# Two token blocks in one pass: mixers and selection products of blocks 2 and 3 beside the gathers of block 1

## The chip, the core and the metric

The kernel runs on one core of a Trainium2 chip. The number that counts is the device time in microseconds. Before the change it is 3224.82 us, the median of three runs from 3224.18 to 3225.63.

The engines are TensorE (PE, its weight loads PEld), VectorE (DVE), ScalarE (ACT), GpSimd (POOL) and SyncE (SP). SP and POOL issue the transfers here.

## What is computed

A backbone of two layers over 512 latent tokens and 256 context tokens, of width 1024, in float32. Layer 0 is an even layer: differential attention with four heads beside a spatial-gating branch. Layer 1 is a Conformer convolution. Each is followed by a PEER feed-forward part, which looks up 128 experts for each token. Cut to what matters:

```python
# layer 0, for a block of 128 tokens
h = modulate(x, sh1, sc1)                        # RMS norm, scale, shift
q, k, v, u, vg = split(h @ w_in)                 # q, u, vg are needed per block
o = (softmax(q0 k0) - lam * softmax(q1 k1)) @ v  # per head
x = x + g1 * (concat(norm(o), u * gate(vg)) @ w_out)
# every layer
h = modulate(x, sh2, sc2)
s = (h @ wq) . keys                              # 16 lists of 128 scores
idx, g = 16 best of the 16 x 16 sums, per head   # 8 heads: 128 experts per token
act = gelu(w_down[idx] . h)
x = x + g2 * sum(g * act * w_up[idx])
```

## The kernel before

The tokens stand in four blocks of 128. The feed-forward part is the bulk: for each block and layer 128 "gathers", each of which brings one expert row of 8 KB to each of the 128 partitions (1.049 MB). POOL issues them (L852) into a ring of eight slots. For each one, DVE forms the dot product (L1500, `dots`), ACT makes the gelu, the share and a diagonal (L1127 to L1129), and PE adds the weighted row into PSUM (L1798, eight matmul records in the trace, four in the built program). PE's products count up `slots_free`, and POOL waits on it before it fills the slot again.

Everything else of a layer is cut into phases of "stages" and placed between the gathers of an earlier block. So while the experts of block 1 are gathered, the kernel computes the layer-0 mixer of block 2 and the selection of its experts. The stages are `norm` (4 phases, 3 without a way back), `heads` (Q), `gating`, `attend` (23 phases), `project` and `select`. `select` has matmul phases (`linear`: a half of a 1024x512 product with a WQ chunk; `scores`: products with the keys), and its last 20 phases are the ranking on DVE.

`Plan.beside` sets the order. Each phase has a cost; the phases are spread so that the sum of costs rises evenly over 116 of a block's 128 gathers in layer 0:

```python
while at < len(phases) and spent + phases[at][2] / 2 < total * (i + 1) / (SLOTS_PER_BLOCK - AHEAD[layer]):
```

With more cost in a block, the phases stand closer. PE runs this order. The other engines run the order of `Plan.later`, in which each phase comes two gathers later (`LOOK`), so that ACT and DVE do not wait for PE with gathers behind them. Each engine works through its own list in order: an operation that waits holds all gathers behind it.

An attention head is a chain over three engines: PE scores (L1691), DVE peaks (L1316), ACT exponentials (L1034, with a table load, and another back for the gelu at L1127), DVE combine (L1325), PE turn (L1536), ACT copy, PE output (L1707). At the end come squares, root and scaling, the projection (L1550, four pieces) and the update of x (L1354, L1356). Three PSUM banks are handed round among the tiles.

The weights stand in HBM in chunks of 2 MB. SP loads them (L791) into two buffers in the order of their first use; the load into a buffer waits until the last product on the chunk before is done. Keys are loaded apart, in halves of 512 KB (L784). A block's mixer needs five chunks (Q, VG, U, two of the output), its selection four WQ chunks and, in layer 0, two key loads, and the pointwise stage of a pair of blocks (`conv_in`) four.

## Time and profile before

| | |
|---|---|
| median of three runs | 3224.82 us |
| span of the profiled execution | 3226.1 us |
| PE busy | 2352.4 us (73%) |
| DVE busy | 2215.5 us (69%) |
| ACT busy | 1284.6 us (40%) |
| moved by DMA | 1286.05 MB, mean 399 GB/s |

The profile is of one execution, which is 1.3 us over the median. Busy PE is not PE at its peak, since matmuls are pipelined. The gathers run from about 270 us to the end: eight blocks, four in layer 0 and four in layer 1. The blocks end at the update of x in `finish` (L1518).

### The profile page before, as it was taken

The page shows a single profiled execution, that of the slowest core. Times are in us where ns is not written, and L with a number is a line of the kernel's source. Part 1 is how long each engine was busy: PE and PEld are TensorE (multiplying, and loading weights), DVE is VectorE, ACT ScalarE, POOL GpSimd, SP SyncE. Part 2 cuts the span into 40 slices and gives each one's busy share as a digit, 9 for nine tenths or more (in the row PEclk, how much of TensorE's full clock was granted, in tenths as well). Part 3 has the DMA queues.
Part 4 walks back from the last instruction along what each step waited for, and adds up shares of the span by engine and source line. Part 5 has one row for each costly group of instructions (what it writes and reads, how often), then busy time and mean ns, then how long its engine had stood idle before and what let it go on. Part 6 is the DMA issues. An engine that isn't in the chain of part 4 may idle for free.

```text
span 3226.1 us, 38561 instructions
## 1 busy us (share of the span) xinstructions
PE 2352.4 (73%) x13032; PEld 919.0 (28%) x13032; DVE 2215.5 (69%) x5652; ACT 1284.6 (40%) x3707; POOL 1194.8 (37%) x1076
## 2 busy tenths in 40 slices
PE   6997778576775878876685796956686667867776
PEld 2335225122341235431151251511143112511110
DVE  2325875866568655869849968599948996795444
ACT  3223463345434553533434534333343433443333
POOL 1102343433334342335433434335433453344332
PEclk9998789688887888887797796967688667966666
DMA  8778999999999999999999999999999999999998
GB/s 333 260 300 344 415 375 423 410 398 406 410 422 414 418 401 421 391 422 410 419 404 416 401 418 420 392 404 397 421 399 421 405 421 391 421 399 422 421 421 357
DMA packets 169766, 1286.05 MB, mean 399 GB/s; under 512 B 19552, under 2 KB 20448, under 8 KB 23392
## 3 DMA queue, kind: packets, MB, share of 16 engines
q0 software_dynamic: 154368, 1124.14, 85.4%
q1 hardware_dynamic: 15200, 159.45, 11.9%
q8 instruction: 102, 1.67, 0.2%
q14 instruction: 96, 0.79, 0.1%
HBM read 1281.42 MB, written 2.10 MB: 398 GB/s over the span
## 4 chain that ended last, share of the span: by engine, by line
DMA 33%; PE 31%; DVE 20%; ACT 8%; issue 7%; POOL 1%; DVEq 0%; SPq 0%; ACTq 0%; POOLq 0%
DMA ring<-in_experts,expert 32%; PE psum L1798 11%; DVE ring L1500 8%; PE psum L1564 7%; PE psum L1578 4%; PE psum L1744 4%; DVE arena L1391 2%; PE psum L1536 1%; PE psum L1595 1%; ACT shares_of L1128 1%; ACT diag L1129 1%; DVE arena L1419 1%; PE psum L1550 1%; ACT acts L1127 1%; ACT L1127 1%
## 5 line engine op out<-in xcount | busy, mean ns | idle before, releaser
L1798 PE MATMUL psum<-ring,diag 64*64 64x512 f32 x8192 | 1430.3, 805 | 746.7 <-ACT diag L1129 739.8
L852 POOL DMA_INDIRECT ring<-in_experts,expert x1024 | 1169.0, 1142 | 1807.0 <-PE psum L1798 1666.0
L1500 DVE CUSTOM_DVE_ANT_0 ring<-ring,h 128x1024 f32<-128x1024 f32 x1024 | 1230.9, 1223 | 530.3 <-DMA ring<-in_experts,expert 499.9
L1127 ACT ACTIVATE acts<-dots 128x1 f32<-128x1 f32 x1024 | 206.7, 202 | 1475.0 <-DVE dots L1500 1431.4
L1798 PEld LDWEIGHTS psum<-ring,diag 64*64 64x64 f32 x8192 | 286.4, 162 | 1719.5 <-ACT diag L1129 1519.6
L1129 ACT ACTIVATE diag<-ident_half,shares_of 128x64 f32<-128x64 f32 x1024 | 356.4, 348 | 33.3
L1128 ACT ACTIVATE shares_of<-acts,gate 128x1 f32<-128x1 f32 x1024 | 302.0, 295 | 33.3
L1391 DVE SCALAR_TENSOR_TENSOR arena<-kept,taps,arena 128x128 f32<-128x128 f32 x960 | 262.6, 345 | 0.1
L1578 PEld LDWEIGHTS psum<-arena,weights 128*128 128x128 f32 x2048 | 234.2, 192 | 48.9 <-issue 47.0
L1578 PE MATMUL psum<-arena,weights 128*128 128x128 f32 x2048 | 245.7, 278 | 0.1
L878 ACT ACTIVATE arena<-psum 128x512 f32<-128x512 f32 (+1 forms) x105 | 65.5, 624 | 206.0 <-PE psum L1578 119.6
L1564 PE MATMUL psum<-weights,arena 128*128 128x512 f32 x272 | 135.5, 644 | 4.7 <-ACTq L962 4.7
L1744 PE MATMUL psum<-arena,weights 128*128 128x256 f32 x512 | 119.1, 386 | 0.4 <-ACTq L962 0.4
L1564 PE MATMUL psum<-weights,ring 128*128 128x512 f32 x240 | 112.2, 612 | 3.7 <-ACTq L917 3.7
L1536 PE MATMUL psum<-ident,arena 128*128 128x128 f32 x464 | 81.2, 328 | 35.4 <-DVEq L1396 8.1
L1744 PEld LDWEIGHTS psum<-arena,weights 128*128 128x128 f32 x512 | 94.6, 190 | 38.6 <-issue 24.4
L1127 ACT ACT_TABLE_LOAD x78 | 100.1, 1283 | 6.0 <-ACT arena L1034 2.0
L833 POOL DMA_DIRECT2D ring<-in_chunks x46 | 24.5, 535 | 198.4 <-PE psum L1595 167.8
L1536 PEld LDWEIGHTS psum<-ident,arena 128*128 128x128 f32 x464 | 64.0, 168 | 101.5 <-issue 50.1
L1316 DVE TENSOR_REDUCE peak<-psum 128x1 f32<-128x768 f32 x32 | 30.5, 952 | 80.6 <-PE psum L1691 80.4
L1500 DVE DVE_READ_ACCUMULATOR2_ANT dots<- 128x1 f32 x1024 | 84.1, 82 | 0.0
L1564 PEld LDWEIGHTS psum<-weights,arena 128*128 128x128 f32 x272 | 53.3, 207 | 86.4 <-issue 80.0
(166 smaller groups left out, 1519.3 us busy)
## 6 DMA issues: line engine op xcount, KB each, us to landing
weights<-in_chunks SPq DMA_DIRECT2D x70, 2048.0 KB
ring<-in_chunks POOLq DMA_DIRECT2D x46, 1024.0 KB, 7.2
ring<-in_experts,expert POOLq DMA_INDIRECT x1024
arena<-in_chunks SPq DMA_DIRECT2D x10, 512.0 KB
x<-in_x SPq DMA_DIRECT2D x1, 2048.0 KB, 19.8
kept<-in_chunks POOLq DMA_DIRECT2D x2, 1024.0 KB, 19.9
out_x<-x SPq DMA_DIRECT2D x4, 512.0 KB
ring<-in_ctx SPq DMA_DIRECT2D x1, 1024.0 KB, 9.6
```

Source lines behind the costliest of these rows:

```text
L852: pool.indirect_dma_start(out=ring[:, k, :], out_offset=None, in_=table, in_offset=bass.IndirectOffsetOnAxis(ap=expert[:, s.b % 2, n:n + 1 ...
L878: step(act.activation(dst, src, ACT.Copy))
L1127: step(act.activation(acts[:, k:k + 1], dots[:, k:k + 1], ACT.Gelu))
L1128: step(act.activation(shares_of[:, k:k + 1], acts[:, k:k + 1], ACT.Copy, scale=gate[:, s.b % 2, n:n + 1]))
L1129: act.activation(diag[:, k, :], ident_half[:], ACT.Copy, scale=shares_of[:, k:k + 1]).then_inc(diag_ready, 1)
L1391: dve.scalar_tensor_tensor(out=acc[:, k, :], in0=z_t[:, k, w + s.b * P:w + (s.b + 1) * P], scalar=taps[:, k, w:w + 1], in1=acc[:, k, :], o ...
L1500: dve.tensor_tensor_reduce(out=ring[:, k, 0:D], in0=ring[:, k, 0:D], in1=h2[:, s.b % 2, :], scale=1.0, scalar=0.0, op0=ALU.mult, op1=ALU.a ...
L1536: ins = pe.transpose(psum[:, t.bank, k * P:(k + 1) * P], src[:, k * P:(k + 1) * P], ident[:])
L1564: ins = pe.matmul(dst, left[:, k, :], buffers[c.buf][:, k, :], start=k == 0 and begin, stop=k == KD - 1, skip_group_check=not begin)
L1578: ins = pe.matmul(dst, buffers[c.buf][:, k, g * P:(g + 1) * P], right[:, k, :], start=k == 0, stop=k == KD - 1)
L1744: ins = pe.matmul(psum[:, t.bank, 2 * g * P:2 * (g + 1) * P], buffers[c.buf][:, k, g * P:(g + 1) * P], h_pair[:, k, :], start=k == 0, stop ...
L1798: pe.matmul(ffn_out[rows_out, r * COLS:(r + 1) * COLS], diag[rows_in, k, :], ring[rows_in, k, D + n * COLS:D + (n + 1) * COLS], start=Fals ...
```

## The change

Before, block 1's gathers carry the mixer and the selection of token block 2, and block 2's gathers carry those of token block 3 and the pointwise stage of blocks 0 and 1 for layer 1. After, block 1's gathers carry the mixers of token blocks 2 and 3 and the selection products of both, with the ranking of block 2. Block 2's gathers carry the norm and ranking of block 3, from scores that were kept (`late_scores`), and the pointwise stage.

A stage of block 3 is the "twin" of block 2's and reads the same chunks while they are in their buffers, so they are loaded once. The two `heads`, the two `gating` and the selection products are taken in turns; the two attentions and projections (a and p, then A and P) come one behind the other. The twin has tiles of its own for its h, its queries and its gated half. In `select(both=True)` a ranking phase costs 4.5 instead of 2.5.

```diff
-EVEN = """
-n0 n1 n2 q0 q1 g0 q2 g1 q3 q4 g2 g3 q5 a0 a1 a2 a3 g4 a4 a5 a6 a7 a8 a9 a10 a11 a12 a13 a14 a15 a16 p0 a17 a18 p1 a19 a20 p2 a21 a22
-p3 p4 p5
+TWO_EVEN = """
+n0 n1 n2 N0 N1 N2 q0 q1 q2 q3 q4 Q0 q5 Q1 Q2 g0 Q3 g1 Q4 g2 Q5 g3 g4 G0 G1 G2 G3 a0 G4 a1 a2 a3 a4 a5 a6 a7 a8 a9 a10 a11 a12 a13 a14
...
-s13 n0 s14 n1 n2 s15 m0 m1 s16 m2 c0 s17 c1 c2 s18 c3 c4 s19 c5 c6 s20 c7 c8 s21 c9 c10 s22 c11 c12 s23 c13 c14 s24 c15
+s0 s1 s2 s3 s4 s5 n0 s6 n1 n2 s7 m0 m1 s8 m2 c0 s9 c1 c2 s10 c3 s11 c4 c5 s12 c6 c7 s13 c8 s14 c9 c10 s15 c11 s16 c12 c13 s17 c14 s18 c15 s19
...
+SELECT_BOTH = [("linear", 0, 0), ("linear", 0, 1), ("late linear", 0, 0), ("late linear", 0, 1)] + [
+    item for q in range(QUARTERS) for item in (
+        [("scores", q, 0)] + ([("linear", q + 1, 0), ("linear", q + 1, 1)] if q + 1 < QUARTERS else [("wait", 0, 0)]) +
+        [("late scores", q, 0)] + ([("late linear", q + 1, 0), ("late linear", q + 1, 1)] if q + 1 < QUARTERS else []))]
...
-        s = Stage("select", layer=layer, b=b, first=first, cost=(1.3,) * (3 if first else 5) + tuple(
-            1.4 if hi - lo == 1 else 2.5 for lo, hi in (FIRST_PIECES if first else PIECES) for _ in range(5)))
+        s = Stage("select", layer=layer, b=b, first=first, cost=(1.3,) * 3 + (1.3,) * (0 if first else 5 if both else 2) + tuple(
+            1.4 if hi - lo == 1 else 4.5 if both else 2.5 for lo, hi in (FIRST_PIECES if first else PIECES) for _ in range(5)))
...
+    def ranks(self, layer, b, late):
+
+        s = Stage("ranks", layer=layer, b=b, cost=(2.5,) * (5 * len(PIECES)))
...
-    def even(b):
-        return written(mixer(b), EVEN)
+    def two(b):
+
+        n, late_n = [p.norm(("x", b + i), None, out, (0, SH1)) for i, out in enumerate((("one", 0), ("late", 0)))]
+        q = p.heads("q", [b + CTX // P], Q_CH)
+        late_q = p.heads("q", [b + 1 + CTX // P], Q_CH, twin=q)
+        g = p.gating(b)
+        late_g = p.gating(b + 1, twin=g)
+        a, o = p.attend(b, p.so_far("topk_ready")), p.project(b, "even")
+        late_a = p.attend(b + 1, p.so_far("topk_ready"), twin=a)
+        late_o = p.project(b + 1, "even", twin=o)
...
-    p.beside(0, 1, [lambda: even(2), lambda: ffn_prep(0, 2)])
-    p.beside(0, 2, [lambda: even(3), lambda: select_and_pointwise(0, 3, 0)])
+    p.beside(0, 1, [lambda: two(2)])
+    p.beside(0, 2, [lambda: ranks_and_pointwise(0, 3, 0)])
...
+                if s.twin:
+
+                    act.wait_ge(S["mixed_ready"], s.mixed_before)
                 evacuate(gated(s)[0], s.ut, tile_ap(s.ut, 512), "u_ready")
...
+                    if h == 0 and s.twin:
+
+                        act.wait_ge(S["x_updated"], s.x_updates)
                     for c in range(2):
...
                 if s.b == 0:
 
                     dve.memset(z_t[:, :, 0:PAD], 0.0)
+                else:
                     dve.memset(z_t[:, :, PAD + SEQ:], 0.0)
```

How the change moves PE's instructions at the front of block 1's gathers. Ahead of the first row stand the block's first gathers; four `ring,diag` products are one gather, `weights,arena` at L1564 is half of a linear of Q, VG or U, and `ident,arena` is a transpose. Before:

```order
L1536 MATMUL psum<-ident,arena 128x128 x8
L1798 MATMUL psum<-ring,diag 64x512 x8
L1564 MATMUL psum<-weights,arena 128x512 x4
L1798 MATMUL psum<-ring,diag 64x512 x4
L1564 MATMUL psum<-weights,arena 128x512 x4
L1798 MATMUL psum<-ring,diag 64x512 x4
L1564 MATMUL psum<-weights,arena 128x512 x4
L1798 MATMUL psum<-ring,diag 64x512 x8
L1564 MATMUL psum<-weights,arena 128x512 x4
```

After (L1603, L1881 and L1631 are the same lines as L1536, L1798 and L1564 before):

```order
L1603 MATMUL psum<-ident,arena 128x128 x8
L1881 MATMUL psum<-ring,diag 64x512 x12
L1603 MATMUL psum<-ident,arena 128x128 x8
L1881 MATMUL psum<-ring,diag 64x512 x4
L1631 MATMUL psum<-weights,arena 128x512 x8
L1881 MATMUL psum<-ring,diag 64x512 x12
L1631 MATMUL psum<-weights,arena 128x512 x4
L1881 MATMUL psum<-ring,diag 64x512 x4
L1603 MATMUL psum<-ident,arena 128x128 x4
L1631 MATMUL psum<-weights,arena 128x512 x4
```

Before, four halves of linears stand one or two gathers apart. After, a second norm's transposes come ahead, the first two halves stand side by side, and a turn of Q and a half of the twin's linear follow each other with no gather between.

PE between the third and the fourth score of the attention of token block 2 (`kept,arena` 128x128 is a head's output at L1707, `ident,arena` x6 the turn of the next head, 128x512 and 128x256 the start of the next score). Before:

```order
L1798 MATMUL psum<-ring,diag 64x512 x12
L1707 MATMUL psum<-kept,arena 128x128 x6
L1798 MATMUL psum<-ring,diag 64x512 x12
L1536 MATMUL psum<-ident,arena 128x128 x6
L1798 MATMUL psum<-ring,diag 64x512 x8
L1691 MATMUL psum<-kept,arena 128x512
L1691 MATMUL psum<-kept,arena 128x256
```

After (L1775 is L1707, L1759 is L1691):

```order
L1881 MATMUL psum<-ring,diag 64x512 x8
L1775 MATMUL psum<-kept,arena 128x128 x6
L1881 MATMUL psum<-ring,diag 64x512 x4
L1603 MATMUL psum<-ident,arena 128x128 x6
L1881 MATMUL psum<-ring,diag 64x512 x4
L1759 MATMUL psum<-kept,arena 128x512
L1759 MATMUL psum<-kept,arena 128x256
```

The same operations stand there in the same order, with four gathers among them instead of eight.

## Rows read from the trace of the kernel before

**Rows 1.** The page: span, the DMA row of 40 slices, the chain by engine.

```profile
span 3226.1 us, 38561 instructions
...
DMA  8778999999999999999999999999999999999998
...
DMA 33%; PE 31%; DVE 20%; ACT 8%; issue 7%; POOL 1%; DVEq 0%; SPq 0%; ACTq 0%; POOLq 0%
```

**Rows 2.** Windows of gather blocks 1, 2, 3, 6 and 7.

```profile
core 0: us, PE busy (x) PEld busy (x) DVE busy (x) ACT busy (x) POOL busy (x), PEclk, DMA share, GB/s
679.00:1052.40 373.40, 264.77 (x1546) 104.64 (x1545) 249.98 (x591) 168.24 (x470) 148.00 (x128) 0.82 1.00 412
1052.40:1449.80 397.40, 319.69 (x1818) 154.45 (x1817) 258.20 (x614) 187.38 (x500) 140.50 (x128) 0.86 1.00 411
1449.80:1810.60 360.80, 243.55 (x1414) 86.52 (x1413) 289.78 (x788) 138.81 (x428) 156.63 (x128) 0.78 1.00 409
2552.00:2903.50 351.50, 247.42 (x1397) 86.59 (x1397) 288.99 (x788) 137.72 (x427) 154.30 (x128) 0.76 1.00 409
2903.50:3190.00 286.50, 203.97 (x934) 32.97 (x937) 141.76 (x232) 97.21 (x345) 111.99 (x116) 0.64 1.01 421
```

**Rows 3.** DMA view of block 1: packets, and what SyncE issued.

```profile
DMA packets 19952, 153.81 MB, mean 412 GB/s; under 512 B 2213, under 2 KB 2213, under 8 KB 2469
...
weights<-in_chunks SPq DMA_DIRECT2D x9, 2048.0 KB
...
arena<-in_chunks SPq DMA_DIRECT2D x2, 512.0 KB
```

**Rows 4.** Lines of block 1: busy us, mean ns, idle before, releasers.

```profile
L1798 PE MATMUL psum<-ring,diag 64*64 64x512 f32 x1024 | 163.9, 749 | 99.1 <-ACT diag L1129 98.5 <-issue 0.2
L1578 PE MATMUL psum<-arena,weights 128*128 128x128 f32 x256 | 30.7, 278 | 0.0
L1564 PE MATMUL psum<-weights,arena 128*128 128x512 f32 x48 | 24.1, 649 | 0.0
L1550 PE MATMUL psum<-weights,arena 128*128 128x512 f32 x32 | 14.8, 605 | 1.0 <-ACTq L880 1.0
...
L1500 DVE CUSTOM_DVE_ANT_0 ring<-ring,h 128x1024 f32<-128x1024 f32 x128 | 153.5, 1223 | 84.3 <-DMA ring<-in_experts,expert 76.8 <-issue 5.4 <-DVE gate L1468 0.8
```

**Rows 5.** Windows: front, select products, ranking, attention tail.

```profile
679.00:739.00 60.00, 52.91 (x248) 17.66 (x246) 35.40 (x64) 29.82 (x79) 23.72 (x21) 0.90 1.00 411
1239.00:1259.00 20.00, 20.00 (x169) 13.68 (x167) 13.50 (x53) 7.25 (x22) 6.95 (x7) 1.00 1.01 419
979.00:999.00 20.00, 12.46 (x72) 2.74 (x64) 19.42 (x56) 7.96 (x25) 9.14 (x8) 0.76 1.01 422
1159.00:1179.00 20.00, 15.01 (x84) 6.41 (x84) 12.29 (x23) 13.96 (x36) 6.76 (x6) 0.83 0.93 364
```

**Rows 6.** Timeline of block 2: start us, us, engine, line, releaser.

```profile
1141.08 1.28 ACT L1034 ACT_TABLE_LOAD   x1
...
1154.77 0.96 DVE L1316 TENSOR_REDUCE peak<-psum 128x1 f32<-128x768 f32 x1 [5.11 <-PE psum L1691]
...
1159.13 1.28 ACT L1034 ACT_TABLE_LOAD   x1
```

**Rows 7.** Timeline of DVE in block 2, two heads in a row.

```profile
1115.33 1.02 DVE L1325 SCALAR_TENSOR_TENSOR arena<-arena,inv_sum 128x768 f32<-128x768 f32 x1
...
1116.27 1.22 DVE L1500 CUSTOM_DVE_ANT_0 ring<-ring,h 128x1024 f32<-128x1024 f32 x1
...
1118.47 0.95 DVE L1316 TENSOR_REDUCE peak<-psum 128x1 f32<-128x768 f32 x1
```

**Rows 8.** Timeline: both updates of x.

```profile
849.87 1.25 DVE L1356 TENSOR_TENSOR x<-x,arena 128x1024 f32<-128x1024 f32 x1
...
1202.27 1.25 DVE L1356 TENSOR_TENSOR x<-x,arena 128x1024 f32<-128x1024 f32 x1
```

**Rows 9.** Chain of block 2, start us, us: a piece of the projection.

```profile
1175.68 3.63 PE psum L1550 x8
```

More of the change, by code:

```diff
@@ L106, in claim, with read @@
         self.claims.setdefault(phase, []).extend(tiles)
-    def read(self, chunk, first, last, tile, part):
-        self.needs.setdefault(first, []).append(chunk)
+    def read(self, chunk, first, last, tile, part, again=False):
+        if not again:
+            self.needs.setdefault(first, []).append(chunk)
         self.dones.setdefault(last, []).append(chunk)
@@ L321, in project @@
         s.tile = self.tile(2)
-        s.chunks = [self.chunk((OUT_CH if which == "even" else PW2_CH) + j) for j in range(2)]
+        s.twin = twin
+        s.chunks = twin.chunks if twin else [self.chunk((OUT_CH if which == "even" else PW2_CH) + j) for j in range(2)]
         s.left_before = self.so_far("left_ready")
@@ L1666, in gating @@
             def gating(s):
[L1667 removed]
+                left = ht_all[:, CTX // P] if s.first else late_h_t if s.twin else h_t
                 vn = gated(s)[1]
@@ L1768, in select @@
                         next(work, None)
+                    elif what == "late linear":
+                        if part == 0:
+                            work = linear_t(s.late_q[q], 0, last_h_t, s.chunks[q])
+                        next(work, None)
+                    elif what == "late scores":
+                        keys = s.keys[q // 2]
+                        pe.wait_ge(keys_landed[keys.place], keys.landed)
+                        pe.wait_ge(S["pq_ready"], s.qt + 2 * q + 2)
+                        t = s.late_s[q]
+                        claim(t)
+                        for g in range(4):
+                            col = 512 * (q % 2) + g * P
+                            ins = pe.matmul(psum[:, t.bank, g * P:(g + 1) * P], pq_t[:, 1, g, :], keys_at[keys.place][:, col:col + P],
+                                            start=True, stop=True)
+                        ins.then_inc(full[t.bank], 1)
                     elif what == "scores":
```

115 lines of the change are left out of this document (78 added, 37 removed).

## The prediction

> **What bounds the kernel now.** I read the page first. The DMA engines are busy in nine or ten tenths of nearly every slice from the start of the gathers on, and the chain that ended last is shared by DMA and TensorE [rows 1]. Then I cut the trace by gather block, at the end of each block's `finish` [rows 2]: block 1 takes 373.4 us, block 2 397.4 us, block 3 360.8 us, at 409 to 412 GB/s with a DMA share of 1.00. The last block, which has nothing beside its gathers, moves 421 GB/s. Block 1 moves 153.8 MB, of it nine chunks of 2048 KB and two key loads of 512 KB [rows 3]: 153.8 MB at 421 GB/s is 365 us of its 373.4. So in layer 0 the transfers set the pace, and a chunk of 2.1 MB costs 5.1 us at 410 GB/s.
>
> The engines are close behind. In block 1 TensorE is busy 264.8 us, 163.9 of it in the gather products, 1.28 us per gather [rows 2, 4]. Where the attention heads run, the pace is already lost in places: 364 GB/s at 1159 to 1179, while the 60 us of norm, heads and gating at the front of block 1 hold 411 GB/s and the select products 419 GB/s with TensorE at 20.00 of 20 us [rows 5]. TensorE full of independent products does not hurt; the attention's round trips do.
>
> **The change, part by part.**
>
> *Traffic.* Block 3's mixer no longer loads its Q, VG, U and two output chunks, its selection no longer loads four WQ chunks, and two key loads go: 9 x 2.097 + 2 x 0.524 = 19.9 MB. All of it leaves block 2; block 1 keeps nine chunks and two key loads. Block 2 then moves 128 x 1.049 + 4 x 2.097 = 142.6 MB. At 410 GB/s that is 348 us; at 421 GB/s it would be 339 us. Its TensorE work falls by block 3's mixer and select, about 94 us of 319.7, and DVE stays at 258.2 us, so nothing but the transfers should bound it. I take 348: minus 49 us (45 to 58).
>
> *Block 1 gets the work.* TensorE's 264.8 us less gathers (163.9), the opening product of a block (about 6) and the way back of one norm (1.5) is 93.4 us of mixer and select [rows 2, 4]. That much is added: 358 us of TensorE in a block whose transfers need 373. At the full clock it is less: a gather product then takes 1.09 us, not 1.28. DVE's side work in block 1 is 250.0 less 164.0 for the dots [rows 2, 4], 86 us with a ranking in it, and what is added has none: at most 336 us. Neither sum passes 373; the waits decide, so I go through the block in three stretches. The numbers of gathers come from the order.
>
> *Gathers 0 to 20: norms, Q heads and gating of both token blocks.* For one token block the products are 24.1 us of linears [rows 4], about 1.5 of norm transposes, 0.8 of Q transposes and 1.2 of gating; for two 55.2. With 21 gathers at 1.28 that is 82 us. The transfers need 21 x 2.49 + three chunks = 68 us, so TensorE decides. At the full clock it is 73; with a stall at each norm it is 90. I take 82. Before, the block's first 60 us held as many gathers, 21 issues on POOL, with one token block's work [rows 5].
>
> *Gathers 21 to 64: the two attentions and projections.* One attention's phases stand over about 19 gathers where block 1 had 36 and block 2 31. A head is a round trip: exponentials on ScalarE, score on TensorE, peaks on DVE, and back. In block 2 it took 18.05 us, from the table load at 1141.08 to that at 1159.13 [rows 6], with six gathers in it, and DVE sat 5.11 us waiting for the score. What would be left with hardly any gathers inside shows at 1112 to 1121 [rows 7]: the exponentials and their table load 3.7 us, combine 1.5, one dot 1.15, two peaks 2.1, one dot 1.15, ScalarE's three operations 1.0. That is 10.6 us. After the change the three round trips between the first and the last exponentials hold 2, 3 and 4 gathers. The first two I price at 10.6; in the third TensorE must do a gather product and a turn before the score, as in [rows 6], and I add 2.9: 13.5. Sum 34.7 us for nine gathers, 3.9 each. From the last exponentials to the update of x block 2 took 43.1 us with 16 gathers, from 1159.13 to 1202.27, in the end TensorE alone (a piece of the projection 3.63 us) [rows 6, 8, 9]; now ten gathers stand there. Six fewer at 1.2 leave 36 us. Ahead of the first exponentials there are 12 us in the first attention and 8 in the second. Together 12 + 34.7 + 36 + 8 + 34.7 + 36 = 161 us for 44 gathers. The transfers need 44 x 2.49 + about 10 = 120. The bounds are 120 (all stalls hidden) and 176, 4.0 us for each gather, a little over the 3.9 of the trips.
>
> *Gathers 65 to 127: norms, selection, ranking.* Before, from the update of x at 851.1 to 1052.4 was 201.3 us [rows 8, 2] with 67 gathers; now 63, so minus 10. Added are one norm and the second token block's WQ products, 30.7 us of TensorE [rows 4], while the order puts one ranking step at every second gather. DVE is already at 19.42 of 20 us there, at 422 GB/s [rows 5]. A half product of 3.8 us and two gather products of 1.28 make 6.4 us where two transfers take 5.0, so a little can show: 0 to 15. Against it the WQ chunks land during the stall before. I take 191 (186 to 206).
>
> Block 1: 82 + 161 + 191 = 434 us, 61 more than 373.4. The slack of the ring of eight slots is no help: it carries one late gather product, not a stretch in which every gather takes 3.7 us.
>
> *New waits.* The second attention's first exponentials wait for `x_updated` of the first projection, and its first score for the PSUM bank that this update frees. Behind both stand the gathers' own operations on ScalarE and TensorE. They are a part of the 8 us above. The twin's copy of u waits for `mixed_ready`, three gathers earlier: nothing. The memset that moves into block 4 is one small operation: nothing.
>
> *Sum.* 3226.1 + 61 - 49 = 3238 us of span. The median of the runs is 1.3 us under the profiled span, so about 3236.5; I say 3236.
>
> **The rivals.**
>
> *Transfers stay the bound (faster).* The chip has shown TensorE at 100% with 419 GB/s [rows 5], the projected sum is 358 of 373 us, and the gaps that the attention leaves now can be filled by the other token block's work. Then block 1 stays at 373 to 392 and the kernel gains 30 to 49: 3176 to 3195. Against it: the written order does not interleave the two attentions, they run one behind the other. 30%.
>
> By the Trainium skill's "Perfetto Trace Analysis", section "Identifying the Most-Contended Engine", matmul busy time is a bad measure of TensorE's headroom, and the busy share of the weight loads a good one. The weight loads of blocks 1 and 2 are 104.6 and 154.5 us [rows 2]; even all of both in block 1 would be under 0.7 of 373 us, so by that rule TensorE has room and this rival is the forecast. No row here shows a block with more than 0.39.
>
> *Gain and loss cancel.* If the attentions take 150 us and the front 80, block 1 is at 421 and the change is worth -1 us. 22% for anything within 0.2%, which is 6.5 us and about what can be told from no change.
>
> *The whole of block 1 is engine-bound (slower still).* If the front takes 90, the attentions 176 and the rest 206, block 1 is at 472 and the kernel at 3275. For it speaks that TensorE's granted clock is 0.83 where it waits in round trips and 1.00 where it is full [rows 5]. 12%, the forecast itself 34%.
>
> *The change does not save its transfers.* It would be so if block 2's chunks were hidden now, but its DMA share is 1.00 and it is 36.6 us longer than block 3 with 15 MB more. 2%.
>
> **How the numbers follow.** Slower is the forecast and the case above it, 46% and 2%: 48%. Same 22%, faster 30%. The range from 3185 to 3262 leaves out the best part of the first rival and the worst of the third; the forecast's own is 3225 to 3255.
>
> **What would show it.** Block 2 should be 345 to 352 us at about 410 GB/s. Block 1 should be about 434 us, with GB/s well under 400, lowest between its 80th and 245th us; the waits of DVE for the score or of TensorE for the diagonals should be the largest there, not DVE's 77 us for landings. The exponentials' table loads should be 10 to 14 us apart with 2 to 4 dots between. If block 1 stays under 395 us, the stage sums of the attentions are wrong; if block 2 doesn't fall under 360, the traffic step is.

## The result and the profile after

The changed kernel takes 3242.97 us in the median (3240.41 to 3247.96, 4 runs), the kernel before 3224.50 us (3223.55 to 3225.63) on the same chip. The ratio is 1.0056, 95% interval 1.0042 to 1.0071: slower by 18.5 us. The forecast was 3236 us, slower. The profiled execution has a span of 3238.4 us.

The page of the changed kernel: the span, the DMA row and the GB/s row of 40 slices, the chain by engine.

```profile
span 3238.4 us, 38588 instructions
...
DMA  8778999998789999999999999999999999999998
GB/s 332 261 297 350 422 377 422 409 373 334 273 335 403 412 421 420 422 421 398 421 401 420 396 416 421 393 404 398 421 398 421 403 421 395 421 390 422 421 421 353
...
DMA 33%; PE 27%; DVE 23%; issue 8%; ACT 7%; POOL 1%; DVEq 0%; SPq 0%; ACTq 0%; POOLq 0%
```

Before, the DMA row held nines from slice 5 on [rows 1]. Now slices 10 to 12 show an 8, a 7 and an 8. They lie in block 1 and move 334, 273 and 335 GB/s: 243 us of the span far under the 421 that the last block reaches. In the chain of what ended last PE has given way to DVE (31 to 27%, 20 to 23%).

Windows of gather blocks 1, 2 and 3, cut at the ends of `finish`. Columns: from and to, length, busy us (and count) of PE, PEld, DVE, ACT and POOL, PE clock, DMA share, GB/s.

```profile
core 0: us, PE busy (x) PEld busy (x) DVE busy (x) ACT busy (x) POOL busy (x), PEclk, DMA share, GB/s
675.70:1116.40 440.70, 356.59 (x2053) 173.01 (x2053) 280.65 (x656) 218.23 (x543) 142.15 (x128) 0.88 0.90 352
1116.40:1458.90 342.50, 237.59 (x1317) 91.20 (x1317) 230.47 (x554) 143.76 (x436) 138.36 (x128) 0.82 1.01 419
1458.90:1821.00 362.10, 247.26 (x1414) 89.62 (x1413) 289.63 (x788) 138.49 (x428) 156.15 (x128) 0.76 0.99 406
```

Against [rows 2] block 1 has grown from 373.4 to 440.7 us, block 2 has shrunk from 397.4 to 342.5, block 3 is what it was (360.8, 362.1). Plus 67.3, minus 54.9, plus 1.3; ahead of block 1 it is 3.3 us less, behind block 3 some 2 us more, and that makes the 12.3 us between the two spans. The DMA view says why block 2 is short (packets and bytes of the stretch, then what SyncE issued):

```profile
DMA packets 19111, 143.47 MB, mean 419 GB/s; under 512 B 2120, under 2 KB 2120, under 8 KB 2120
...
weights<-in_chunks SPq DMA_DIRECT2D x4, 2048.0 KB, 11.5
```

143.5 MB, four chunks, 419 GB/s: it runs at the pace of the transfers. The same view of block 1, with its GB/s in 40 slices of 11 us:

```profile
GB/s 420 420 247 370 359 362 315 373 395 294 314 344 191 277 334 248 286 286 286 255 234 393 419 327 405 293 295 357 376 407 425 419 422 407 419 422 421 420 419 423
DMA packets 20132, 155.14 MB, mean 352 GB/s; under 512 B 2235, under 2 KB 2235, under 8 KB 2491
...
weights<-in_chunks SPq DMA_DIRECT2D x9, 2048.0 KB, 11.7
```

Nine chunks as before [rows 3]. Apart from the first two slices, only the last quarter runs at about 420 GB/s (407 to 425). The lowest slices (191 to 286) lie where the two attentions run, but for one of 247 in the front, the third slice.

The next windows cut block 1 into the stretches of the prediction: up to the first exponentials (below: the front), the first attention up to its update of x, what lies before the next exponentials, the second attention, and all behind it (below: the rest).

```profile
675.70:766.40 90.70, 80.94 (x347) 29.84 (x346) 51.87 (x100) 48.03 (x112) 27.54 (x25) 0.93 0.92 360
766.40:837.70 71.30, 58.95 (x288) 26.18 (x288) 37.94 (x69) 41.05 (x93) 20.28 (x19) 0.86 0.82 306
837.70:845.60 7.90, 5.16 (x28) 1.88 (x28) 5.61 (x9) 2.95 (x7) 3.50 (x3) 0.96 0.89 314
845.60:917.00 71.40, 57.99 (x292) 24.70 (x292) 37.91 (x68) 41.07 (x94) 20.80 (x18) 0.84 0.75 276
917.00:1116.40 199.40, 153.56 (x1106) 90.42 (x1099) 147.33 (x411) 85.14 (x239) 70.03 (x64) 0.87 0.97 394
```

And the same three stretches of the kernel before, with one attention:

```profile
679.00:748.30 69.30, 56.55 (x264) 18.26 (x262) 39.26 (x70) 32.73 (x86) 25.60 (x23) 0.87 1.00 412
748.30:849.80 101.50, 77.11 (x452) 29.84 (x448) 61.02 (x110) 56.37 (x151) 43.78 (x37) 0.86 0.99 400
849.80:1052.40 202.60, 131.12 (x842) 56.54 (x835) 149.71 (x412) 79.15 (x234) 78.62 (x68) 0.79 1.01 419
```

At 421 GB/s the bytes of the front, 90.7 us at 360 GB/s, could have been moved in 77.6 us; 13.1 us are lost. In this way the five stretches lose 13.1, 19.5, 2.0, 24.6 and 12.8 us, together 72; before it was 1.5, 5.1 and 1.0. So of the 64 us that are lost anew 39 stand between an attention's first exponentials and its update of x (19.5 + 24.6 - 5.1), 2 between the attentions, and 23 where TensorE works off the norms, Q, V, G, U and selection products.

### The profile page after: what moved, and what is told of

The parts are those of the page before. It is cut to its first block, busy times and chain, and to the rows that moved or that the text cites. A ratio compares the mean times of both kernels' runs of the same rounds, so it can differ in the third digit from the quotient of the medians.

```text
span 3238.4 us, 38588 instructions
## 1 busy us (share of the span) xinstructions
PE 2369.2 (73%) x13040; PEld 930.5 (29%) x13040; DVE 2218.9 (69%) x5658; ACT 1289.6 (40%) x3716; POOL 1196.1 (37%) x1076
## 4 chain that ended last, share of the span: by engine, by line
DMA 33%; PE 27%; DVE 23%; issue 8%; ACT 7%; POOL 1%; DVEq 0%; SPq 0%; ACTq 0%; POOLq 0%
DMA ring<-in_experts,expert 33%; PE psum L1881 9%; DVE ring L1567 9%; PE psum L1631 6%; PE psum L1645 4%; DVE arena L1457 2%; PE psum L1812 2%; PE psum L1617 1%; PE psum L1662 1%; POOL ring L906 1%; ACT diag L1194 1%; ACT shares_of L1193 1%; PE psum L1603 1%; DVE arena L1485 1%; ACT acts L1192 1%
## 5 line engine op out<-in xcount | busy, mean ns | idle before, releaser
L1881 PE MATMUL psum<-ring,diag 64*64 64x512 f32 x8192 | 1431.8, 805 | 732.5 <-ACT diag L1194 729.6
L1881 PEld LDWEIGHTS psum<-ring,diag 64*64 64x64 f32 x8192 | 284.8, 162 | 1714.9 <-ACT diag L1194 1531.9
L1645 PEld LDWEIGHTS psum<-arena,weights 128*128 128x128 f32 x1792 | 207.6, 194 | 42.8 <-issue 37.3
L1645 PE MATMUL psum<-arena,weights 128*128 128x128 f32 x1792 | 217.4, 281 | 1.3 <-ACTq L1016 1.3
L1631 PE MATMUL psum<-weights,arena 128*128 128x512 f32 x272 | 129.7, 622 | 1.7 <-ACTq L1016 1.7
L1631 PE MATMUL psum<-weights,ring 128*128 128x512 f32 x240 | 112.3, 612 | 3.7 <-ACTq L971 3.7
L1812 PEld LDWEIGHTS psum<-arena,weights 128*128 128x128 f32 x512 | 98.7, 198 | 44.2 <-issue 29.7
L1603 PE MATMUL psum<-ident,arena 128*128 128x128 f32 x468 | 81.3, 326 | 39.8 <-DVE arena L1294 8.9
L1192 ACT ACT_TABLE_LOAD x79 | 101.4, 1283 | 5.8 <-ACT arena L1094 1.9
L1603 PEld LDWEIGHTS psum<-ident,arena 128*128 128x128 f32 x468 | 63.9, 167 | 104.6 <-issue 43.2
L1419 DVE TENSOR_TENSOR arena<-psum,g_row 128x1024 f32<-128x1024 f32 x8 | 9.8, 1225 | 95.0 <-PE psum L1631 63.6
## 6 DMA issues: line engine op xcount, KB each, us to landing
x<-in_x SPq DMA_DIRECT2D x1, 2048.0 KB, 19.5
```

Of the source, the lines that this page charges most:

```text
L1192: step(act.activation(acts[:, k:k + 1], dots[:, k:k + 1], ACT.Gelu))
L1603: ins = pe.transpose(psum[:, t.bank, k * P:(k + 1) * P], src[:, k * P:(k + 1) * P], ident[:])
L1631: ins = pe.matmul(dst, left[:, k, :], buffers[c.buf][:, k, :], start=k == 0 and begin, stop=k == KD - 1, skip_group_check=not begin)
L1645: ins = pe.matmul(dst, buffers[c.buf][:, k, g * P:(g + 1) * P], right[:, k, :], start=k == 0, stop=k == KD - 1)
L1812: ins = pe.matmul(psum[:, t.bank, 2 * g * P:2 * (g + 1) * P], buffers[c.buf][:, k, g * P:(g + 1) * P], h_pair[:, k, :], start=k == 0, stop ...
L1881: pe.matmul(ffn_out[rows_out, r * COLS:(r + 1) * COLS], diag[rows_in, k, :], ring[rows_in, k, D + n * COLS:D + (n + 1) * COLS], start=Fals ...
```

## The experiments

Each run has its own kernel before beside it on the same chip; the ratios are to that. Block lengths are those of one profiled execution each. How well they repeat shows in stretches that an edit leaves alone: the second attention took 71.4 us in the changed kernel and in `e2_late_eighth`, 71.2 in `e10_front_quarter`, and the rest 199.4 and 199.2 us. "Trips" are the three distances between the exponentials of one attention's four heads.

**Is it the density, or the added work?** `e5_dense` takes the kernel before and counts the phases of token block 2's mixer with 0.354 of their cost, so that they stand among the first 31 gathers of block 1 instead of 59. No work is added, no transfer goes.

```diff
-        return written(mixer(b), EVEN)
+        return written(mixer(b), EVEN, 0.354 if b == 2 else 1.0)
```

> The kernel before, with one number changed: the phases of token block 2's mixer in block 1 get 0.354 of their cost, so they stand among 31 gathers instead of 59 and the selection is spread over the rest. No work and no transfer is added or removed. The attention's three round trips then hold 3, 3 and 4 gathers, nearly as in the change. Theory (density costs): the exponentials follow one another after about 10.6, 10.6 and 13 us, the way from the last exponentials to the update of x takes 36 to 39 us, and block 1 takes about 394 us, 20 more than before (10 to 28). Rival (the added work costs, not how close it stands): block 1 stays within 5 us of 373.

Measured: 3251.23 us (3249.69 to 3252.76), ratio 1.0077 (1.0057 to 1.0097). Its block 1 took 393.6 us. Windows of the attention and of what comes behind it in the block, then the table loads of its four exponentials (count, duration, first and last start):

```profile
731.50:808.70 77.20, 58.67 (x304) 25.32 (x303) 39.16 (x73) 41.84 (x96) 21.20 (x20) 0.87 0.80 292
808.70:1072.60 263.90, 174.11 (x1062) 67.10 (x1059) 184.50 (x469) 102.28 (x318) 106.53 (x96) 0.76 1.01 421
```

```profile
L1034 ACT ACT_TABLE_LOAD  x4: 1283/1283/1283, 730.2 to 769.5; - x4
```

With 20 gathers in the attention instead of 38 the block takes 20.2 us longer, as expected. Nearly the whole loss stands in the attention, at 292 GB/s (23.7 us by the sum above; the front, at 413, loses 1.0); everything behind it runs at 421 and gives nothing back. TensorE was busy 58.67 of 77.2 us: it had room, and did not help. The rival, a DMA-bound block that absorbs the denser attention, falls.

The parts came out otherwise than the block. The four loads span 39.3 us, where 34.2 were expected: the trips are 12.0, 12.1 and 15.3 us, not 10.6, 10.6 and 13. From the last load to the update of x it is 39.1 us. In the first trip an operation of the gating stage lies in DVE's part of the loop, in the second DVE waits for the score; neither is so in the first two trips of the changed kernel:

```profile
738.50 1.13 DVE L1303 SCALAR_TENSOR_TENSOR arena<-psum,sgu_bias,arena 128x128 f32<-128x128 f32 x4
...
752.99 0.96 DVE L1316 TENSOR_REDUCE peak<-psum 128x1 f32<-128x768 f32 x1 [3.40 <-PE psum L1691]
```

So a trip of three gathers is 10.6 us only when nothing else stands in the loop and the score is there in time.

**What is in the round trip?** `e1_no_exp` leaves out the exponentials of token blocks 2 and 3 in layer 0 (a linear function in their place), and with them the changes of ScalarE's table.

```diff
-                        step(act.activation(probs[h % 2][c], tile_ap(t, KEYS), ACT.Exp,
+                        step(act.activation(probs[h % 2][c], tile_ap(t, KEYS), ACT.Identity if s.b >= 2 else ACT.Exp,
```

> The changed kernel with the softmax exponentials of token blocks 2 and 3 left out (a linear function of the same shape, which needs no other activation table, so the two table loads per head go too). Theory (a head is one chain over the engines): each of the six round trips between exponentials gets shorter by the table load on the chain, 1.3 us, to about 9.3 us where it was 10.6, and each tail by 1.3 to 2.6: block 1 takes 426 to 432 us instead of 440.8. Rival (block 1 is bound by TensorE's or DVE's sum of work): both sums are unchanged, and block 1 stays within 3 us of 440.8.

Measured: 3227.94 us (3220.53 to 3230.87, 8 runs), ratio 1.0003 (0.9992 to 1.0013); block 1 423.6 us. From its timeline of ScalarE, two heads' first operations (start us, us):

```profile
771.35 0.88 ACT L1094 ACTIVATE arena<-psum,neg_peak 128x768 f32<-128x768 f32 x1
...
780.49 0.88 ACT L1094 ACTIVATE arena<-psum,neg_peak 128x768 f32<-128x768 f32 x1
```

The first trip falls from 10.6 to 9.1 us (771.35 to 780.49). In the changed kernel ScalarE has, in one trip:

```profile
776.92 0.90 ACT L1094 ACTIVATE arena<-psum,neg_peak 128x768 f32<-128x768 f32 x1
...
778.16 0.90 ACT L1094 ACTIVATE arena<-psum,neg_peak 128x768 f32<-128x768 f32 x1 [0.25 <-ACT arena L1094]
...
779.32 1.28 ACT L1192 ACT_TABLE_LOAD   x1 [0.17 <-ACT arena L1094]
...
786.19 1.28 ACT L1094 ACT_TABLE_LOAD   x1
787.48 0.90 ACT L1094 ACTIVATE arena<-psum,neg_peak 128x768 f32<-128x768 f32 x1
```

and DVE between the two:

```profile
779.30 0.17 DVE L1387 RECIPROCAL inv_sum<-expsum 128x2 f32<-128x2 f32 x1 [3.49 <-ACTq L1098]
...
779.75 1.02 DVE L1390 SCALAR_TENSOR_TENSOR arena<-arena,inv_sum 128x768 f32<-128x768 f32 x1
780.69 1.22 DVE L1567 CUSTOM_DVE_ANT_0 ring<-ring,h 128x1024 f32<-128x1024 f32 x1
...
782.89 0.95 DVE L1381 TENSOR_REDUCE peak<-psum 128x1 f32<-128x768 f32 x1
...
783.99 1.23 DVE L1567 CUSTOM_DVE_ANT_0 ring<-ring,h 128x1024 f32<-128x1024 f32 x1
```

The loop is ScalarE (two exponentials from 776.92), DVE (combine, dot, peak, peak, dot, to 785.2), ScalarE (three operations of the gather, table load), exponentials at 787.48. Nothing in it waits for a transfer or for TensorE. ScalarE does the operations of two gathers in the first trip and of three in the second, and both take 10.6 us. Without the function changes the first is 1.4 us shorter. The second load (779.32) lay beside DVE's combine, off the loop; what goes from the loop is the load at 786.19. The attentions came to 64.0 and 64.1 us; they gave 14.7 us back and the block 17.1, where 9 to 15 were expected. So what left with the exponentials is a quarter of the 67 us that block 1 grew, and nearly as much as the 18.5 us of the result. Not all of it need be the table loads: TensorE's mean granted clock in the two attentions also rose, from 0.86 and 0.84 to 0.92 and 0.95 of full, and that part was not separated. The same edit was not tried on the kernel before.

**Is TensorE the limit in the other stretches?** `e2_late_eighth` leaves out seven eighths of the selection products of token block 3, `e10_front_quarter` three quarters of its Q, VG and U products. The main line of each edit:

```diff
-                            work = linear_t(s.late_q[q], 0, last_h_t, s.chunks[q])
+                            work = linear_t(s.late_q[q], 0, last_h_t, s.chunks[q], 1)
```

```diff
+                    if two and 0 < k < KD - 1:
+                        continue
```

> The changed kernel with seven eighths of block 3's selection products left out (each query is formed from 128 of the 1024 channels): TensorE loses about 27 us of work in the last stretch of block 1, where it shows at 20.00 us of 20 with 315 to 362 GB/s; transfers, DVE and ScalarE keep theirs. Theory (two causes: round trips in the attentions, a full TensorE in the selection products): up to the second update of x nothing changes (within 2 us), and the stretch from there to the end of block 1 falls from 199 us to 188 to 192; block 1 about 431. Rival (DVE's ranking or the chunk loads bound that stretch): it stays within 3 us of 199.

> The changed kernel with three quarters of the twin's Q, VG and U products left out (two of the eight pieces of 128 channels are done), so TensorE loses about 18 us of work in the first stretch of block 1; everything else is as it was. Theory (the front is TensorE-bound, at 82 us by the sum): from the start of block 1 to the table load of the first attention's first exponentials it takes 89 us now, and falls to 71 to 78. The rest of block 1 is unchanged, block 1 about 427. Rival (the chunk loads and the two norms bound the front): 86 us or more.

Measured: e2 3236.05 us (8 runs), ratio 1.0034 (1.0023 to 1.0046), block 1 431.4; the x of the second attention comes at 241.2 us into the block, as in the changed kernel (241.3), and the rest takes 190.2 us instead of 199.4. e10 3236.94 us (8 runs), ratio 1.0031 (1.0019 to 1.0044), block 1 429.5. The rest of e2, and the front of e10:

```profile
919.10:1109.30 190.20, 132.69 (x882) 64.74 (x875) 147.10 (x411) 85.00 (x239) 73.30 (x64) 0.84 1.00 410
```

```profile
675.60:755.30 79.70, 66.53 (x312) 23.61 (x310) 51.90 (x101) 47.70 (x111) 27.90 (x25) 0.91 0.96 385
```

In e2 the rest is at 410 GB/s again (before 419): confirmed. In e10 the front is 79.7 us instead of 90.7; up to the table load it is 78.5 instead of 89.4, a little over the 71 to 78 that were expected, and block 1 is 2.5 us over its 427. TensorE's busy time there fell by 14.4 us (80.94 to 66.53), not by 18, and 11 of them came back. At 385 GB/s the front still lies 7 us above its transfers, so TensorE was the larger part of its loss, and not all of it. What the lines and the chain show agrees: two of the costliest lines of TensorE in block 1 (busy us, mean ns, idle before), a window of the rest, and four pieces of the chain in it:

```profile
L1881 PE MATMUL psum<-ring,diag 64*64 64x512 f32 x1024 | 155.5, 703 | 56.3 <-ACT diag L1194 55.9
...
L1645 PE MATMUL psum<-arena,weights 128*128 128x128 f32 x256 | 32.2, 287 | 1.3 <-ACTq L1016 1.3
```

```profile
956.00:976.00 20.00, 20.00 (x172) 15.36 (x165) 11.22 (x44) 7.70 (x25) 5.27 (x6) 1.00 0.86 315
```

```profile
962.49 3.77 PE psum L1645 x32
966.26 0.89 PE psum L1849 x8
967.16 1.88 PE psum L1881 x16
969.03 3.77 PE psum L1645 x32
```

In the chain nothing but TensorE follows on TensorE: 3.77 us of selection product, one or two gathers of 0.94 to 1.02 us, again 3.77. A half product with one gather is 4.8 us, where the transfer of that gather needs 2.5; so this window moves 315 GB/s with TensorE busy 20.00 of 20 us, while the kernel before had 419 at 20.00 of 20 [rows 5]. The gather products in these two windows (before at 1239 to 1259, then after at 956 to 976; eight records are one gather):

```profile
L1798 PE MATMUL psum<-ring,diag 64*64 64x512 f32 x64 | 8.0, 605 | 0.0
L1881 PE MATMUL psum<-ring,diag 64*64 64x512 f32 x48 | 6.1, 606 | 0.0
```

Eight gathers against six. TensorE full does not by itself slow the gathers; how many gathers stand among the products decides. (The window before also holds more of the chunk loads: 3.0 of its 8.4 MB, against 2.1 of 6.3.)

**Only the mixers together.** `e3_mixers_only` leaves the selection of token block 3 in gather block 2, so only the Q, VG, U and output chunks are shared. The edit's main lines:

```diff
-        late_scores.append(select.late)
-        return order + alone(norm) + alone(late_norm) + alone(select)
+        return order + ffn_prep(0, b)
```

> One part of the change alone: both mixers in block 1 sharing their five chunks, but block 3's selection, with its own four chunks and two key loads, back in block 2. Theory: the attentions stand as in the change (round trips of 10 to 14 us, tails of 37 to 40), the rest of block 1 is without the second selection's products and takes 188 to 194 us instead of 199; block 1 about 431. Block 2 moves 152 MB: about 371 us. Together 802 against 770.8 before: the kernel takes about 3256 us, slower than the change (3248 to 3262). Rival (the change's loss comes from the doubled selection products): block 1 falls to 400 or below and the kernel is at or under 3226.

Measured: 3253.80 us (2 runs), ratio 1.0085 (1.0065 to 1.0105); block 1 429.2, block 2 363.8. The kernel and block 1 came out where they were expected, but by luck: the parts did not. The attentions did not stand as in the change. With less cost in the block each spreads over 24 gathers and takes 80.6 and 81.8 us, of which the transfers of 24 gathers would be 60; the trips of the first are 10.6, 14.2 and 16.6 us. The rest took 157.5 us where 188 to 194 were expected. By the same sum as above the two attentions lose 16.1 and 21.2 us: their loss is there without the second selection. The rest loses 12.0 us too, without a second selection in it; there DVE is full of the closer ranking (19.17 of 20 us at 328 GB/s, from 1049.3 on). Block 2, with no attention in it, moved 153.4 MB at 422 GB/s, and so is 7 us better than expected.

**Split the attentions.** `e4_split` keeps both norms, Q and gatings in block 1 but moves block 3's attention and projection back into block 2. It still saves three chunks. The edit's main line:

```diff
-    p.beside(0, 2, [lambda: ranks_and_pointwise(0, 3, 0)])
+    p.beside(0, 2, [lambda: late_attention(3), lambda: select_and_pointwise(0, 3, 0)])
```

> Block 1 takes the norm, Q heads and gating of both token blocks (Q, VG and U loaded once), but only the attention, projection and selection of token block 2; the attention and projection of block 3 go back into block 2 with their own output chunks, and so does block 3's selection. Three chunks are saved, 6.3 MB, 15 us at 410 GB/s. Theory (the attention's round trips between few gathers cost the time): both attentions have gathers enough again (about 31 and 37 from first phase to last), so block 1 stays at 373 to 380 us, block 2 falls from 397 to about 382, and the kernel is 8 to 16 us faster than before: 3209 to 3217. Rival (any work of the second token block added to block 1 costs its TensorE time): block 1 grows by the 24 to 28 us of the added norm, linears and gating, and the kernel is 8 to 13 us slower than before.

Measured: 3234.92 us (3227.96 to 3239.65, 10 runs), ratio 1.0023 (1.0013 to 1.0032). A miss: 9 us slower, where 8 to 16 faster was expected. It is the time that the rival gave, 8 to 13 us slower, but not by its mechanism: block 1 grew by 14 us, not by 24 to 28, and block 2 shrank by 9 instead of 15. Block 1 387.4, block 2 388.3. Windows of its front, first attention and rest in block 1, and of the attention in block 2:

```profile
678.00:795.10 117.10, 101.34 (x463) 34.42 (x466) 69.05 (x131) 59.89 (x154) 40.60 (x39) 0.89 0.98 392
795.10:882.90 87.80, 67.92 (x392) 27.11 (x384) 51.10 (x91) 50.43 (x129) 37.31 (x32) 0.90 0.98 392
882.90:1065.40 182.50, 117.93 (x766) 53.43 (x763) 138.91 (x395) 71.47 (x207) 67.27 (x59) 0.78 1.00 405
1079.30:1180.10 100.80, 74.77 (x432) 29.14 (x432) 58.67 (x102) 55.47 (x148) 42.17 (x37) 0.86 0.94 369
```

By the same sum as above it loses 8.1, 6.1 and 6.9 us in block 1, where before it was 1.5, 5.1 and 1.0, and 12.4 in the attention of block 2, where before it was 3.8. The front holds twice the products, and the attention of block 1 stands among 31 gathers, where it was 38. What three chunks save, 15 us, is lost again in pieces of 1 to 9 us. I had put these at nothing, because the kernel before hides such an attention nearly. Why the attention of block 2 loses more than before with 37 gathers in it, instead of 32, stays open.

**Spread wider, or narrower.** A block's phases are spread over 116 of its 128 gathers. `e6_split_wide`, `e7_before_wide` and `e8_after_wide` spread them over 124 in e4, in the kernel before and in the changed one.

```diff
-AHEAD = (12, 8)
+AHEAD = (4, 8)
```

> The split version with the phases of layer 0 spread over 124 of a block's 128 gathers instead of 116. Nothing is added or left out. Theory (what the split lost is density: its selection and ranking stand closer, the stretch after the projection took 9 us longer than before): each block of layer 0 gets 7 percent more gathers for the same phases; block 1 falls from 387 to 378 to 383 us, block 2 from 388 to 382 to 386, and the kernel is at 3222 to 3230, within 0.2 percent of before. Rival (the split's loss is in the shared front of block 1, with the twin's linears and few gaps for loads): no change from 387 and 388, the kernel stays at about 3235.

> The kernel before with the phases of layer 0 spread over 124 gathers instead of 116, the control for the wider spread. Theory: block 1 is bound by its transfers at 412 GB/s with room on every engine, so spreading gives nothing: blocks 1 and 2 within 3 us of 373 and 397, kernel within 5 us of before. Rival (the quiet last gathers are where the ring refills, and they are needed): 5 to 15 us slower.

> The changed kernel with the phases of layer 0 spread over 124 gathers instead of 116. The attentions hold about three gathers more in all, and the ranking more. Theory (a gather inside a chained stretch costs about 1.2 us, outside 2.5): block 1 falls from 441 to 433 to 438 us, the kernel to 3234 to 3240. It does not come back to 3226, since the round trips are still 10 to 14 us. Rival (the time is set by the sums of work and the number of chains, whatever the spread): block 1 stays within 2 us of 441.

Measured: e6 3237.07 us, 1.0027 (1.0016 to 1.0038), blocks 385.3, 383.7 and 367.7, a miss: no faster than e4 (1.0023), where a gain was expected. Its blocks 1 and 2 gain 7 us on e4, block 3 gives 5 back (e4: 362.8). e7 3226.98 us, 1.0002 (0.9992 to 1.0012): blocks 1 and 2 gain 7 us (370.4 and 393.3), block 3 gives 4 back. e8 3256.95 us, 1.0089 (1.0072 to 1.0107), block 1 447.1, miss: it was expected at 433 to 438. In e8 the attentions hold 21 and 20 gathers, more than 19 as meant, but take 74.9 and 77.7 us for it, 3.6 us for two gathers more and 6.3 for one, where 1.2 for each was assumed; the front grew by 5.9 us, and the rest fell by 9.5. So I tried the other side: `e11_after_narrow` gives block 1 of the changed kernel 108 and leaves all other blocks as they are, at 116 in layer 0.

```diff
-... total * (i + 1) / (SLOTS_PER_BLOCK - AHEAD[layer]):
+... total * (i + 1) / (SLOTS_PER_BLOCK - (20 if layer == 0 and b == 1 else AHEAD[layer])):
```

> The changed kernel with block 1's phases spread over 108 gathers instead of 116, the other way from the wider spread, which made block 1 7 us longer. First theory (a gather more inside a chained stretch costs 1.2 us, a gather outside 2.5): 8 gathers fewer inside make block 1 about 8 us longer, 446 to 451. Second theory, from the wider spread (all stretches but the last twelve gathers are bound by engines at 3 us and more per gather, the quiet gathers at the end take 2.35): block 1 gets 3 to 8 us shorter, 433 to 438, and the kernel is still slower than before.

Measured: 3260.57 us (4 runs), ratio 1.0107 (1.0091 to 1.0124), block 1 455.1, longer than either theory said. Of the 14.4 us that it grew, 13 are in the rest: 212.4 us for 67 gathers, 3.17 each, as in the changed kernel (199.4 for 63) and not the 2.5 of the first theory. The attentions, with a gather less each, give 3.5 back, and the front takes 4.8 more for two gathers fewer. By the sum above the fronts are where both kernels lose most anew: 21 us in e8 and in e11, against 13.1. Window of the front of e8, of e11, and TensorE's transposes in that of e11:

```profile
681.70:778.30 96.60, 85.09 (x364) 30.78 (x362) 54.17 (x105) 48.95 (x114) 27.62 (x26) 0.92 0.88 328
```

```profile
682.50:778.00 95.50, 81.63 (x331) 30.65 (x330) 50.72 (x98) 46.48 (x106) 24.68 (x23) 0.89 0.85 328
```

```profile
L1603 PE MATMUL psum<-ident,arena 128*128 128x128 f32 x24 | 4.8, 356 | 8.9 <-DVE arena L1294 5.6 <-DVE arena L1343 3.3
```

Both fronts run at 328 GB/s (the changed kernel 360). In e11 TensorE sits 8.9 us before the transposes, waiting for DVE's norms, where it was 2.3 in the changed kernel. So in e11 the norms' round trip lies bare. In e8 that wait is 3.2 us, and more of the idle time stands before the gather products (8.2 us, against 4.6 in the changed kernel). In e8 block 0 is spread over 124 gathers too; in e11 it is not, so block 0 cannot be the common cause. What two gathers more or fewer move in the front was not taken apart further.

`e9_before_wide12` is what e7 suggests: the kernel before, 124 gathers in blocks 1 and 2 alone.

> The kernel before with the wider spread (124 instead of 116 gathers) in blocks 1 and 2 of layer 0 alone. With it in all of layer 0, block 1 took 371.3 and block 2 389.1 us where they had 373.4 and 397.4, and block 3 gave 6.7 us back. Theory (block 2's phases stood close, and its round trips get a gather more each): blocks 1 and 2 keep the 8 to 10 us, block 3 stays at 361, and the kernel is at 0.997 to 0.999 of before, which would beat both kernels. Rival (what one block gains is only shifted to the next, since the chunks for it load later): blocks 1 to 3 sum to the same 1131 us and the ratio is 1.000.

Measured: 3223.93 us (3219.70 to 3230.32, 11 runs) against 3227.71 (21 runs), ratio 0.9988 (0.9979 to 0.9997); blocks 370.4, 392.4, 362.5. (The expectation's figures for e7 are not those of its trace, which has 370.4, 393.3 and 4 us given back.) It lies 0.12% under the kernel before, which its interval only just tells from none; as the best of many variants that is weak evidence of a gain.

**The attentions of the kernels together.** From the first exponentials to the update of x in blocks 1 and 2, by the gathers whose operations ScalarE does in between:

```
gathers   us            kernel                    2.49 us each
18        70.5, 68.7    e11                       44.8
19        71.3, 71.4    the changed kernel        47.3
19        64.0, 64.1    e1, no exponentials       47.3
20        77.2, 77.7    e5, e8                    49.8
21        74.9          e8                        52.3
24        80.6, 81.8    e3                        59.8
31        87.8          e4                        77.2
32        89.8, 92.0    before and e5, block 2    79.7
33        94.9          e6                        82.2
35        96.1          e7, block 2               87.2
37        100.8         e4, block 2               92.1
38        101.5         before, block 1           94.6
39        104.2         e6, block 2               97.1
41        105.4         e7                        102.1
```

A line through these 20 attentions of ten of the profiles (all but e2, e9 and e10) is about 40 us plus 1.6 us for each gather; without the two of e1 it is 44 plus 1.5, and no attention lies more than 4 us off that one. By either line an attention has a fixed price of 40 us or more, and only from about 45 gathers on (40 / 0.9) would the transfers cover it. That is a fit to 18 to 41 gathers; no run had more, and for one gather more or less it is no forecast, as e8 shows. With 19 gathers an attention takes 24 us more than their transfers, twice.

## Why the prediction was right

*Traffic* (block 2: 348 us). It came to 342.5 us: 142.6 MB were forecast and 143.5 moved, at 419 GB/s instead of the 410 that I chose. The bound of 339 at 421 was nearer. The 410 was the mean of a block which lost some us to an attention; with the attention gone, the pace is that of the last block. Of the 54.9 us by which block 2 got shorter, about 47 are the 20 MB at 419 GB/s and 8 are this pace for what was left. TensorE's work there fell by 82 us, not by 94, and DVE's by 28, where the prediction had it stay at 258.2; neither bound the block.

*TensorE and DVE sums.* 358 us forecast, 356.6 measured; DVE at most 336, measured 280.7. The 336 took the whole 86 us of side work twice; the ranking in it stands there once, and what was added is 31 us. That neither sum fills the block and the waits decide was right. DVE's own waits in block 1, by the lines:

```profile
L1567 DVE CUSTOM_DVE_ANT_0 ring<-ring,h 128x1024 f32<-128x1024 f32 x129 | 153.9, 1222 | 39.9 <-DMA ring<-in_experts,expert 36.5 <-DVE gate L1534 1.0 <-DVE arena L1301 0.8
L1381 DVE TENSOR_REDUCE peak<-psum 128x1 f32<-128x768 f32 x16 | 15.2, 951 | 8.2 <-PE psum L1759 8.2
```

The wait for landings (76.8 us before, [rows 4]) is down to 36.5. That for the score is only 8.2 us. I had written that DVE's wait for the score or TensorE's for the diagonals would be the largest. TensorE's is, with 55.9 us, but it was so before as well (98.5 us, [rows 4]), and so it is no sign of the mechanism. DVE's idle time is no longer at one place; in the trip above it waits 3.5 us for ScalarE's exponentials.

*Front* (82 us, 90 with a stall at each norm; 94 with the 12 up to the first exponentials). Measured 89.4 to the first table load. TensorE was busy 80.9 of it, and e10 shows that its products were most of the loss. "TensorE decides" was right. The 73 us that the prediction gives for the full clock do not follow from its own terms: 55.2 and 21 times 1.09 are 78.

*Attentions* (three trips 34.7, tail 36, 8 between: 161 with the 12). Trips 34.0 (10.6, 10.6, 12.9), tail from the last exponentials 37.3; the second 35.5 (10.6, 10.6, 14.3), tail 36.0; 7.9 between. Counted from the table load, as the 36 were, the tails are 38.6 and 37.2. The 10.6 us, put together from rows of the kernel before, came out to the tenth, twice in each attention, and in the order of operations that was assumed. That nothing else came into them is partly luck: in e5, with 20 gathers in the attention, an operation of the gating stage and a late score did, and the trips were 12.0 and 12.1. The assumption under the tail, 1.2 us for a gather more or less, is near the 1.6 of the line above; single steps are uneven, from nothing (two to three gathers in a trip) to 6 us (the second attention of e8).

*Rest* (191 us, 186 to 206): 199.4. Inside the bounds. Of the 0 to 15 us that the second WQ product could show I had taken nothing; it showed 8. e2 shows that it is this product: without seven eighths of it the rest takes 190.2. This term is the miss of block 1: front, attentions and what lies between came to 241.3 us, 243 forecast.

*Sum.* +61 and -49 were forecast, +67.3 and -54.9 measured. The two terms were each 6 us small, and that the errors cancel in the span (3238 forecast, 3238.4 measured) is luck. The median of the runs lies 4.6 us above the span of the profiled one, since that was the fastest of the four; so 3243, not 3236.

*The rivals.* That the transfers stay the bound fell: 352 GB/s in block 1. Matmul busy time was 356.6 of 440.7 us there and the weight loads 173.0, a share of 0.39. The Trainium skill's "Perfetto Trace Analysis", section "Identifying the Most-Contended Engine", has TensorE's headroom judged by such a share, beside the share of peak arithmetic; 0.39 reads as room. Here it misleads for two stretches: in e10 and e2 taking TensorE work away shortened them at once, although the share of the weight loads there was 0.33 and 0.45 in the changed kernel (29.84 of 90.7 us, 90.42 of 199.4). In the attentions there was room, as e5 shows, and it did not help. That the change would not save its transfers fell with block 2 at 342.5 us. The worst case of 472 us did not come; the two gains and losses did not cancel either, with 440.7 against the 421 which that needed.

## What to carry to other kernels

Beside a stream of gathers, price a chain that goes from engine to engine (here an attention) as a fixed time plus a part per gather, and compare it with what the transfers take for the gathers that stand among it: here 40 us, 1.6 and 2.49. Merging two stages to save their loads pays only if the gathers around each chain stay many enough; 20 MB saved and one attention fewer were 55 us, the two denser chains and the fuller TensorE cost 67. A block that runs at the full rate of the transfers has no slack, so what one stretch lost was not made up later (e5: 421 GB/s for 264 us behind the loss).

## What the runs showed of the hardware

- With its exponentials in place and two or three gathers on ScalarE between, the distance of two heads' exponentials was 10.6 us in 22 trips of seven kernels, 9.9 once (e11, with two dots on DVE instead of three or four) and 12.0 and 12.1 in e5, where a gating operation or a late score came into the loop. In the two trips of 10.6 us of the changed kernel's first attention ScalarE and DVE hand over to each other: DVE waits 3.5 to 4.6 us for the exponentials, ScalarE 1.9 to 3.7 us for the dots, and neither waits for a transfer or a product. It is the length of this order of operations, not a limit of an engine: the longest single operation in it takes 1.28 us.
- A table load takes 1.283 us and the operation behind it starts right away (786.19 and 787.48 above). Leaving out both loads of a head, 2.57 us, shortened a trip of two gathers by 1.4 us only. The Trainium skill's "ScalarE: Activation LUTs", section "What ACT_TABLE_LOAD costs", has 1283 ns for the load, with which the trace agrees, and 2.66 us for a switch with a drain; here no such gap stands before the load (the operation ahead ends 0.02 to 0.2 us earlier) or behind it, and a trip of 10.6 us holds both loads.
- 419 to 422 GB/s is what the 16 DMA engines gave in three long stretches with no attention in them (block 2 of the changed kernel 419, what follows the attention in e5 421, block 2 of e3 422), most of it in gathers of 1 MB.

Left open: which step of the front grows in e8 and in e11; how much of e1's gain is TensorE's clock; and what would happen if the two attentions were interleaved instead of run one behind the other, which is the obvious way to fill their gaps and was not tried. That the second attention moves 276 GB/s where the first has 306 at the same length is told by the bytes: neither stretch loads chunks to speak of (none and 0.75 MB), the first moves 21.8 MB of gathers, which is 20.7 of them, while TensorE works off 19, and so fills the ring; the second moves 18.9 MB, 18.0 of them, while TensorE works off 20, and so empties it.
